# A depthwise convolution inside a decoder block: all taps on TensorE, with diagonal matrices from VectorE

### Which function is being tuned?

```python
def _conv_module(u, conv_w, conv_b, ln_g, ln_b, w_pw_out):
    a, gt = u[..., :C_CONV], u[..., C_CONV:]            # C_CONV = 512 channels
    h = a * jax.nn.sigmoid(gt)                          # GLU
    h = lax.conv_general_dilated(                       # depthwise, CONV_WIDTH = 31 taps
        h, conv_w[:, None, :].astype(h.dtype), window_strides=(1,),
        padding=[(CONV_WIDTH - 1, 0)],
        dimension_numbers=('NWC', 'WIO', 'NWC'), feature_group_count=C_CONV) + conv_b
    h = jax.nn.silu(_layernorm(h, ln_g, ln_b))
    return h @ w_pw_out

# beside it, a sparse attention whose keys an indexer picks:
    rel = jax.nn.relu(jnp.einsum('bqhd,bsd->bqhs', qib, k_idx))
    score = jnp.einsum('bqh,bqhs->bqs', wb, rel).astype(jnp.float32)
    score = jnp.where(causal[None], score, -jnp.inf)
    _, idx = lax.top_k(score, topk)                     # 256 of 2048 keys for each query
```

### What does the change do?

All four chunks go to TensorE. ScalarE no longer builds diagonals; VectorE builds them, eight to an instruction (a multiplication of the identity, read eight times, by eight weights, each read 128 times), into one half of a double buffer. There are 16 such batches in place of VectorE's 62 taps. In the list, two taps follow each step of the last key group (16 in all), three follow each of the 32 index units (96), and the last twelve stand in the first three rounds of the search, four in each. The stages of the layer norm begin when no tap is left, two rounds later than before. `ACC` is written by ScalarE from the taps' banks for all four chunks, and the taps use PSUM banks 0 and 1 instead of 0 and 2.

```diff
-    XR_PAIRS, DIAGONALS, BUILT_AHEAD = 3, 12, 8
+    XR_PAIRS, BATCH = 3, 8
...
-    TAP_ITEMS = [(ch, k) for ch in range(1, KC, 2) for k in range(TAPS)]
-    TAP_BANK = {1: 0, 3: 2}
-    DVE_TAPS = [(ch, k) for ch in range(0, KC, 2) for k in range(TAPS)]
-    pe_taps, dve_taps = ([("tap", i) for i in range(len(TAP_ITEMS))], [("dve_tap", i) for i in range(len(DVE_TAPS))])
+    TAP_ITEMS = [(ch, k) for ch in range(KC) for k in range(TAPS)]
+    TAP_BANK = {ch: ch % 2 for ch in range(KC)}
+    BATCHES = [(ch, k, min(BATCH, TAPS - k)) for ch in range(KC) for k in range(0, TAPS, BATCH)]
+    BATCH_END = [TAPS * ch + k + n for ch, k, n in BATCHES]
+    pe_taps = [("tap", i) for i in range(len(TAP_ITEMS))]
...
             if g == GROUPS - 1:
-                ORDER += [("idx", u) for u in IDX_OF[0][2 * k:2 * k + 2]] + some(dve_taps, 2) + some(pe_taps, int(k > 4))
+                ORDER += [("idx", u) for u in IDX_OF[0][2 * k:2 * k + 2]] + some(pe_taps, 2)
...
     for n, u in enumerate([u for gr in range(1, GROUPS) for u in IDX_OF[gr]]):
-        ORDER += BEFORE.get(n, []) + [("idx", u)] + some(dve_taps, 1 + n % 2) + some(pe_taps, 2)
-    ORDER += dve_taps + [("first", 0), ("highs", 0), ("lows", 0)]
+        ORDER += BEFORE.get(n, []) + [("idx", u)] + some(pe_taps, 3)
+    ORDER += [("first", 0), ("highs", 0), ("lows", 0)]
...
     for i in range(BITS):
-        ORDER += [("try", i)] + some(beside, int(i > 0)) + some(pe_taps, 2)
-        if i >= 1 and (stages[0:1] != [("co", 0)] or not beside):
+        convolved = not pe_taps
+        ORDER += [("try", i)] + some(beside, int(i > 0)) + some(pe_taps, 4)
+        if i >= 1 and convolved and (stages[0:1] != [("co", 0)] or not beside):
             ORDER += some(stages, 1)
         ORDER += [("pick", i)]
...
+    for j in range(len(BATCHES)):
+        ORDER.insert(ORDER.index(("tap", BATCH_END[j - 2] if j > 1 else 0)) + int(j > 1), ("diagonals", j))
...
-            def diagonal(i):
-
-                ch, k = TAP_ITEMS[i]
-                if i >= DIAGONALS:
-                    act.wait_ge(tap_pe, i - DIAGONALS + 1)
-                w = vec[:, V_CW + TAPS * ch + k:V_CW + TAPS * ch + k + 1]
-                a.activation(DG[:, i % DIAGONALS, :], ident[:, :], ACT.Copy, scale=w).then_inc(diagonal_built, 1)
...
-            def dve_tap(i):
-                ch, k = DVE_TAPS[i]
-                acc = ACC[:, ch, :].rearrange("p (b n) -> p b n", b=2)
-                src = GLU[:, ch, :, HALO - TAPS + 1 + k:HALO - TAPS + 1 + k + P]
-                w = vec[:, V_CW + TAPS * ch + k:V_CW + TAPS * ch + k + 1]
...
-                    v.scalar_tensor_tensor(out=acc, in0=src, scalar=w, in1=acc, op0=ALU.mult, op1=ALU.add).then_inc(tap_dve, 1)
+            def diagonals(j):
+                ch, k, n = BATCHES[j]
+                if j >= 2:
+                    dve.wait_ge(tap_pe, BATCH_END[j - 2])
+                w = vec[:, V_CW + TAPS * ch + k:V_CW + TAPS * ch + k + n]
+                v.tensor_tensor(out=DG[:, j % 2, 0:n, :], in0=ident[:, :].unsqueeze(1).broadcast_to([P, n, P]),
+                                in1=w.unsqueeze(2).broadcast_to([P, n, P]), op=ALU.mult).then_inc(diagonals_built, 1)
...
                     if k == 0:
 
-                        pe.wait_ge(kv_kept, GROUPS - 1)
+                        pe.wait_ge(kv_kept, GROUPS - 1 + ch % 2)
                         pe.wait_ge(glu_done, ch + 1)
-                    pe.wait_ge(diagonal_built, i + 1)
-                    mm(PS[:, TAP_BANK[ch], 0:OWN].rearrange("p (b n) -> p b n", b=2), DG[:, i % DIAGONALS, :],
+                        if ch >= 2:
+                            pe.wait_ge(taps_copied, ch - 1)
+                    if k % BATCH == 0:
+                        pe.wait_ge(diagonals_built, BATCHES.index((ch, k, min(BATCH, TAPS - k))) + 1)
+                    mm(PS[:, TAP_BANK[ch], 0:OWN].rearrange("p (b n) -> p b n", b=2), DG[:, (4 * ch + k // BATCH) % 2, k % BATCH, :],
                        GLU[:, ch, :, HALO - TAPS + 1 + k:HALO - TAPS + 1 + k + P], start=k == 0, stop=k == TAPS - 1).then_inc(tap_pe, 1)
```

More of the change, by code:

```diff
@@ L127, in build_block @@
             if g == GROUPS - 1:
-                ORDER += [("idx", u) for u in IDX_OF[0][2 * k:2 * k + 2]] + some(dve_taps, 2) + some(pe_taps, int(k > 4))
+                ORDER += [("idx", u) for u in IDX_OF[0][2 * k:2 * k + 2]] + some(pe_taps, 2)
                 ORDER += {1: [("conv", 2)], 3: [("conv", 3)], 5: [("conv", 4)], 7: [("conv", 5)]}.get(k, [])
     g = GROUPS - 1
-    BEFORE = {0: [("scale", g - 1), ("keep", g), ("cols", g)], 2: [("conv", 6)], 3: [("sums", g)], 4: [("rest", g - 1), ("rstd", g)],
+    BEFORE = {0: [("scale", g - 1), ("keep", g), ("cols", g)], 2: [("sums", g), ("conv", 6)], 4: [("rest", g - 1), ("rstd", g)],
               6: [("conv", 7)], 8: [("spread", g), ("turn", g)], 10: [("scale", g)], 14: [("rest", g)], 28: [("q", 0)]}
     for n, u in enumerate([u for gr in range(1, GROUPS) for u in IDX_OF[gr]]):
-        ORDER += BEFORE.get(n, []) + [("idx", u)] + some(dve_taps, 1 + n % 2) + some(pe_taps, 2)
-    ORDER += dve_taps + [("first", 0), ("highs", 0), ("lows", 0)]
+        ORDER += BEFORE.get(n, []) + [("idx", u)] + some(pe_taps, 3)
+    ORDER += [("first", 0), ("highs", 0), ("lows", 0)]
     beside = [("q", j) for j in range(1, N_Q)] + [("gate", d) for d in range(2 * KD)]
@@ L146, in build_block @@
         last = TAP_ITEMS.index((ch, TAPS - 1))
-        ORDER.insert(ORDER.index(("tap", last)) + 2, ("taps_out", ch))
+        ORDER.insert(ORDER.index(("tap", last)) + 1, ("taps_out", ch))
+    for j in range(len(BATCHES)):
+        ORDER.insert(ORDER.index(("tap", BATCH_END[j - 2] if j > 1 else 0)) + int(j > 1), ("diagonals", j))
     RING = [w for w in ORDER if w[0] in ("own_spread", "qi", "wi", "wi_turn", "cols", "spread", "turn", "idx", "conv", "q", "gate", "mean", "var", "co")]
@@ L243, in build_block @@
         GLU, ACC, SIG = sb("GLU", [P, KC, 2, P + HALO], f32), sb("ACC", [P, KC, OWN], f32), sb("SIG", [P, 2, WIDE], f32)
-        DG = sb("DG", [P, DIAGONALS, P], f32)
+        DG = sb("DG", [P, 2, BATCH, P], f32)
         ident, ones = sb("ident", [P, P], f32), sb("ones", [P, P], f32)
@@ L283, in build_block @@
         sig_done, glu_done, gate_done = sem("sig_done"), sem("glu_done"), sem("gate_done")
-        tap_dve, diagonal_built, tap_pe, taps_copied = sem("tap_by_dve"), sem("diagonal_of_taps_built"), sem("tap_by_pe"), sem("taps_copied")
+        diagonals_built, tap_pe, taps_copied = sem("diagonals_of_taps_built"), sem("tap_by_pe"), sem("taps_copied")
         cand_ready, counted_dve, slopes_ready, lows_ready, highs_ready, counted_act = sem("candidate_ready"), sem("counted"), sem("slopes_ready"), sem("lower_bits_ready"), sem("upper_bits_ready"), sem("counted_by_act")
@@ L524, in keys_hi @@
                 a.activation(VV[:, 4 * gr:4 * gr + 4, 0:DH], VS[:, gr % 2, :, :], ACT.Copy).then_inc(v_hi, 1)
-            def diagonal(i):
-                ch, k = TAP_ITEMS[i]
-                if i >= DIAGONALS:
-                    act.wait_ge(tap_pe, i - DIAGONALS + 1)
-                w = vec[:, V_CW + TAPS * ch + k:V_CW + TAPS * ch + k + 1]
-                a.activation(DG[:, i % DIAGONALS, :], ident[:, :], ACT.Copy, scale=w).then_inc(diagonal_built, 1)
[L534 to L540, removed]
             def taps_out(ch):
-                act.wait_ge(tap_pe, TAPS * (ch // 2 + 1))
+                act.wait_ge(tap_pe, TAPS * (ch + 1))
                 a.activation(ACC[:, ch, :], PS[:, TAP_BANK[ch], 0:OWN], ACT.Identity, bias=vec[:, V_CB + ch:V_CB + ch + 1]).then_inc(taps_copied, 1)
@@ L600, in _ @@
                     a.activation(SIG[:, n // 2 % 2, :], PS[:, BANK["conv", n], 0:WIDE], ACT.Sigmoid).then_inc(sig_done, 1)
-                elif kind == "tap":
-                    diagonals_to(n + BUILT_AHEAD)
                 elif kind == "taps_out":
@@ L979, in _ @@
                     glu(n // 2)
-                elif kind == "dve_tap":
-                    dve_tap(n)
+                elif kind == "diagonals":
+                    diagonals(n)
                 elif kind == "first":
@@ L1277, in _ @@
                 elif kind == "mean":
-                    pe.wait_ge(tap_dve, len(DVE_TAPS))
-                    pe.wait_ge(taps_copied, KC // 2)
+                    pe.wait_ge(taps_copied, KC)
                     for ch in range(KC):
```

### Where does the old version spend its time?

How to read it: one execution, slowest core, us unless ns; L and a number is a source line. 1 busy time by engine, 2 the same in 40 slices (tenths; PEclk the granted TensorE clock), 3 DMA queues, 4 the chain that set the end, 5 groups by cost and what they waited for, 6 DMA issues and landing times.

```text
span 734.0 us, 9158 instructions; the slowest of 8 cores (728.9 to 734.0 us)
## 1 busy us (share of the span) xinstructions
PE 555.1 (76%) x3393; PEld 497.1 (68%) x3393; DVE 517.9 (71%) x797; ACT 338.2 (46%) x576; POOL 245.2 (33%) x154
## 2 busy tenths in 40 slices
PE   3678987798957887505026788878699999999994
PEld 2447876697847787504014677777599999999993
DVE  5598888679999999999998878755253333343333
ACT  3435663466753444104404666744364444444441
POOL 6663623430115266302165100017512332222333
PEclk9888998899996988856556889999989999999998
DMA  9844520100004245301100000005546665556551
GB/s 230 268 121 118 172 87 30 57 29 29 23 7 114 87 146 199 115 0 40 47 0 0 1 1 1 1 29 179 157 151 177 201 194 178 183 187 176 197 174 58
DMA packets 20285, 76.48 MB, mean 104 GB/s; under 512 B 2256, under 2 KB 2384, under 8 KB 19728
## 3 DMA queue, kind: packets, MB, share of 16 engines
q1 hardware_dynamic: 18368, 69.07, 30.1%
q10 hardware_dynamic: 1872, 6.82, 3.5%
HBM read 74.83 MB, written 1.05 MB: 103 GB/s over the span
## 4 chain that ended last, share of the span: by engine, by line
PE 46%; DVE 36%; issue 6%; ACT 6%; DMA 4%; POOL 1%; SPq 1%; POOLq 0%; DVEq 0%; ACTq 0%
PE PS L1184 10%; DVE TIE L830 9%; PE PS L1157 8%; PE PS L1158 8%; PE PS L1159 8%; DVE SINK L830 4%; DMA XR<-x_columns 4%; PE PS L1319 3%; DVE SC L801 2%; DVE change L880 2%; ACT PROBS L658 2%; DVE ACC L824 1%; DVE PROBS L1062 1%; ACT DG L532 1%; DVE cand L882 1%
## 5 line engine op out<-in xcount | busy, mean ns | idle before, releaser
L409 POOL TENSOR_TENSOR WS<-RAW,WS 128x1024 fp32r<-128x1024 f32 x62 | 148.7, 2405 | 380.7 <-ACT WS L501 380.7
L501 ACT ACTIVATE WS<-RAW 128x1024 fp32r<-128x1024 f32 x114 | 119.8, 1052 | 68.6 <-DMA RAW<-weights 32.1
L1157 PE MATMUL PS<-XN,WS 128*128 128x256 f32 (+1 forms) x256 | 84.2, 329 | 28.0 <-POOL WS L409 17.7
L1159 PE MATMUL PS<-HF,WS 128*128 128x256 f32 x352 | 99.6, 283 | 0.0
L1158 PE MATMUL PS<-HF,WS 128*128 128x256 f32 x352 | 99.6, 283 | 0.0
L1157 PE MATMUL PS<-HF,WS 128*128 128x256 f32 x352 | 99.6, 283 | 0.0
L1126 DVE TENSOR_TENSOR HP<-PS,TS 128x256 f32<-128x256 f32 x22 | 9.3, 425 | 115.5 <-PE PS L1159 115.5
L1158 PE MATMUL PS<-XN,WS 128*128 128x256 f32 (+1 forms) x256 | 81.4, 318 | 0.0
L1159 PE MATMUL PS<-XN,WS 128*128 128x256 f32 (+1 forms) x256 | 80.8, 316 | 0.0
L1157 PEld LDWEIGHTS PS<-XN,WS 128*128 128x128 f32 x256 | 56.3, 220 | 30.7 <-issue 10.2
L1158 PEld LDWEIGHTS PS<-HF,WS 128*128 128x128 f32 x352 | 67.5, 192 | 0.8
(11 more groups left out here) (244 smaller groups left out, 1324.6 us busy)
## 6 DMA issues: line engine op xcount, KB each, us to landing
RAW<-weights SPq DMA_DIRECT2D x114, 512.0 KB, 4.2
XR<-x_columns ACTq DMA_DIRECT2D x13, 512.0 KB, 4.9
XR<-x_columns SPq DMA_DIRECT2D x3, 512.0 KB, 9.7
M<-distances SPq DMA_DIRECT2D x1, 1536.0 KB, 9.3
XT<-own_columns SPq DMA_DIRECT2D x1, 1280.0 KB, 17.5
ROWS<-own_rows SPq DMA_DIRECT2D x1, 1024.0 KB, 13.0
XO<-own_rows SPq DMA_DIRECT2D x1, 1024.0 KB, 7.9
out<-NY SPq DMA_DIRECT2D x2, 512.0 KB, 2.8
```

The source lines that it names most:

```text
L409: ins = g.tensor_tensor(out=split_of(c, 1), in0=raw_of(c), in1=split_of(c, 0).bitcast(f32), op=ALU.subtract)
L501: a.activation(split_of(c, 0), raw_of(c), ACT.Copy).then_inc(w_hi, 1)
L1157: mm(o, wh, src[:, 0, k, 0:n], start=k == 0, stop=False)
L1159: ins = mm(o, wl, src[:, 0, k, 0:n], start=False, stop=k == KD - 1)
```

### How fast was the old version?

| | |
|---|---|
| time, median of 3 runs | 734.67 us (732.97 to 736.01) |
| the profiled execution's own time | 735.88 us |
| its span (slowest core) | 734.0 us |
| busy over the span: PE, DVE, ACT, POOL | 76%, 71%, 46%, 33% |
| the chain that ended last: PE, DVE, ACT | 46%, 36%, 6% of the span |
| first and second count of a search (line 830) | start at 209.94 us |

### What happened to the run time?

The edit cost 1.1% of the run time.

The changed kernel takes 743.36 us (median of four runs; its ratio to the kernel before is 1.0112, 95% interval 1.0072 to 1.0153): it is slower by about 8 to 9 us. The profiled execution spans 743.1 us on its slowest core against 734.0. Ratios leave out runs in which some cores had a lower clock, and of the experiment with 50 matmuls put in place, where that came behind the search in nearly all runs, only what ends with the search is read.

A forecast was written before the change was run, and what follows sets the result against it. The prediction took TensorE, full where index units and taps share the engines before the search, as the bound. It summed 734.7 + 12 us of delay before the first count + 1 us in the search to about 747 us, range 739 to 755.

The forecast's parts named there:

- TensorE paces the units, and a tap costs it 0.44 us.: Index units before the search: TensorE is full, so 50 more taps add 22 us; a unit takes 1.76 us, not 1.32.
- Of 22 us more on TensorE, 8 fall into its gaps, and 12 us of delay remain ahead of the search after some 2 us more that close.: Before the search: 14 us from 32 longer units, 8 us in TensorE's idle places, partly closing; first count 12 us later.
- Neither saving ends the stretch, since TensorE has no gap to give.: Before the search: VectorE's some 8 us less and ScalarE's lost diagonals bring no earlier end, as TensorE is full.
- One more microsecond in the search, where the layer norm waits for the last taps.: In the search: twelve more taps, 5 us of TensorE, run beside VectorE, with a stall of perhaps 1 us.
- The other side, 727 us, if VectorE paced the units.: Before the search: VectorE's late index-bank reads set the pace, its 8 us saved count; faster by over 0.5%: chance 0.09.

### Why was the prediction right, and which of its terms was off?

The prediction said slower, 747 us in a range of 739 to 755, because TensorE was full in the stretch where taps and index units share the engines and was given more; measured were 743.4 us. The direction and its cause were right. That the number came close is in part luck: the delay ahead of the search was 5.1 us and not 12, and 2.8 us came in places for which the prediction had 1.

*TensorE paces the units, and a tap costs it 0.44 us.* Right, and the main cause of the outcome: TensorE, full in that stretch, got 50 more matmuls. The time from one index unit to the next became 1.76 us, the number forecast. With only TensorE's matmuls halved in the changed kernel, all waits and all of VectorE's work kept, the kernel took 731.1 us, 0.993 of the kernel before and 1.8% less than the changed one, with the first count of the search 15.6 us earlier. With VectorE's building of the diagonals cut to a third instead, it took 744.2 us: nothing gained.

*Of 22 us more on TensorE, 8 fall into its gaps, and 12 us of delay remain ahead of the search after some 2 us more that close.* As a statement on TensorE's load alone this was close: when the kernel before was given 50 more matmuls of a tap's size, with VectorE and ScalarE left as they were, its first count came 10.2 us later in one arrangement and 10.0 us in another. But gaps of TensorE took up only part of the rest. With the 50 matmuls repeated next to the old ones, its idle time shrank by 6.8 us (17.2 to 10.4); 2.1 us came from its clock, which was low for less time, 1.9 us from VectorE, which no longer lagged so far behind TensorE at the end (4.0 to 2.1 us), and 0.5 from an earlier start. The clock and the lag were not in the sum.

*"Neither saving ends the stretch, since TensorE has no gap to give."* This is the step that failed. The lighter VectorE (together with ScalarE rid of its diagonals and the last group's mean squares moved ahead by a step of the list, which weren't taken apart) was worth 5 us at the first count: 218.1 us with the larger load of TensorE and VectorE's taps, 213.2 us with the same load and the batches. TensorE had no gap from 180 to 200 us, but 17 us of them from 95 to 214 us, all but 0.6 us waits for VectorE, and from 108 to 120 us VectorE was busy 11.9 of 12 us while TensorE did 6. The relief shows in the key group ahead of the 17th index sum, which comes 51.1 us after the first instead of 56.1: TensorE is idle for 3.0 us less on its way and loses 2.6 us less to the low clock. The prediction read the bound of one stretch and applied it to the whole way. So the term of 12 us should have been about 10 less 5, and was measured at 5.1. The sum itself adds up to 747.7 us; it was given as about 747.

*One more microsecond in the search, where the layer norm waits for the last taps.* The search grew by 2.0 us, but not for that. With half of the taps' matmuls it was still 165.3 us long, and in the kernel before with 50 matmuls repeated, whose list for the search is untouched, it was 165.4 us; before it was 162.7, in the changed kernel 164.7. A later start alone doesn't lengthen it either: with the 50 matmuls in other places it began as late and took 163.2 us. What grew shows in single instructions. In the kernel before, VectorE's four subtractions that split the swish (its instructions on this tile: min/median/max ns, first and last start) took 0.42 us each, almost wholly between two operations of GpSimd (the second view, a timeline):

```profile
L916 DVE TENSOR_TENSOR SW<-ACC,SW x4: 414/416/417, 266.1 to 267.1; 128x256 fp32r<-128x256 f32 x4
```

```profile
260.75 4.71 POOL L409 TENSOR_TENSOR WS<-RAW,WS 128x1024 fp32r<-128x1024 f32 x2 [0.39 <-ACT WS L501]
267.20 2.65 POOL L409 TENSOR_TENSOR WS<-RAW,WS 128x1024 fp32r<-128x1024 f32 x1 [1.74 <-ACT WS L501]
```

In the changed kernel, on the timeline of VectorE and then of GpSimd,

```profile
281.87 5.83 DVE L897 TENSOR_TENSOR SW<-ACC,SW 128x256 fp32r<-128x256 f32 x4
```

```profile
281.99 2.56 POOL L413 TENSOR_TENSOR WS<-RAW,WS 128x1024 fp32r<-128x1024 f32 x1 [0.80 <-ACT WS L505]
284.93 2.50 POOL L413 TENSOR_TENSOR WS<-RAW,WS 128x1024 fp32r<-128x1024 f32 x1 [0.38 <-ACT WS L505]
```

the same four took 5.83 us and end when GpSimd's two subtractions end. The Trainium skill, "SBUF — State Buffer", section "Who interferes with whom", says that a VectorE instruction with two inputs in SBUF contends with a GpSimd instruction that reads SBUF, and calls the port pair that the two share an exclusive lock. The trace agrees with that: 5.83 us against 1.4, beside counts with one input that take 2.34 us whether GpSimd works or not. The cores of the changed kernel differ by it. On four of them the four subtractions take 6.1 us added up, as here, and the search 166.2 to 166.8 us; on the other four they take 1.65 us, as before, and the search 162.3 to 164.0, where it was 162.0 to 163.6. In the kernel before with 50 matmuls repeated, the search's instructions with two inputs grew from 47.4 to 50.1 us, as much as the search, and all others stayed at 122.7. It isn't only those with two inputs: on the slowest core of the changed kernel one operation on 128 x 2 elements with one input took 1.93 us beside GpSimd, and 0.17 on another core without it. That a search meets GpSimd at other places when it starts at another time, and that this is all of the 2.0 us, was argued from the traces and not tried by itself.

*The rest.* Behind the attention, counted from VectorE's last row maximum in it, the changed kernel is 0.8 us longer (263.5 us against 262.7, mean of the cores). No run here explains it; in the kernel before with 50 matmuls repeated this part is 264.8 us, so it isn't tied to where the taps are computed.

*The other side, 727 us, if VectorE paced the units.* The runs give it a place: it needs TensorE's load to stay about where it was. Halving the matmuls of the changed kernel, which leaves 58 ahead of the search where the kernel before has 62, is that case, and gave 731.1 us.

### What carries over to other kernels?

When two engines are both full in a stretch, moving work from one to the other is a trade, and both sides have to be summed over the whole way to the next common point, not only over the stretch where the busy share is highest: here TensorE's 22 us more cost 10 at the first count, and the lighter VectorE gave back 5. Taking the two loads apart in four kernels (each load high or low) gives both prices, and matmuls that nobody reads are a cheap way to add a load. The two prices depend on each other: the first count stood at 208.1 us with VectorE's load high and TensorE's low, 218 with both high, 213.2 with TensorE's alone high and 197.6 with both low, so TensorE's load cost 10 us beside the heavy VectorE and 15.6 (for 54 matmuls) beside the light one. Filler work has to stand where the real work would stand, and even then a wait that it fills isn't a gain if the engine that is waited for is still late.

### What did the runs show of the hardware that was not expected?

- A gap of 6.5 us on TensorE brought the lower of the two clocks (0.58 and 0.57 granted in 112 to 120 us, the gap ending at 114.0); in the changed kernel, where the gap is 1.3 us, that stretch stayed at 1.00. Work that fills a gap is therefore partly paid for by the clock. The same gap doesn't always cost it: after a wait of 2.2 us, the same on all cores of the changed kernel, the clock fell on six cores (0.59 granted from 100 to 104 us on the slowest one) and on two it stayed at 1.00.
- A multiplication on VectorE of which both inputs are read with repeats (128 x 1024 results from a 128 x 128 identity and 8 weights) took VectorE 1.22 us (mean of nine in the changed kernel with half its matmuls), as long as the layer norm's multiplication of 128 x 1024 elements, 1.225 us. In the changed kernel the mean of nine from 150 to 215 us was 1.47 us because of a single one: it started at 161.93 us beside a GpSimd subtraction that ran from 161.58 to 164.29 and took 3.44 us, while the other eight took 1.22 to 1.23.
